# Hybrid attention and delta-rule layer on 8 cores: order of the hand-over loads, place of the value turns, engine of the value scaling

## The chip, the cores and the metric

The kernel runs on the 8 cores of one Trainium2 chip, with the same program on every core. A run's time is the device time of the slowest core, in microseconds (us). The profile is one execution, and its page and the traces below are of core 6, the slowest of that execution, unless another core is named.

## What is computed

The layer takes 1024 tokens of 1024 features behind 16 meta tokens. It runs two branches on the same normed rows and adds them through gates. The part that matters here is the second branch, a gated delta rule over 8 heads:

```python
A = jnp.where(strict, jnp.einsum('bhnid,bhnjd->bhnij', kb, k) * L, 0.0)
Tm = lax.linalg.triangular_solve(eye + A, jnp.broadcast_to(eye, A.shape), left_side=True, lower=True, unit_diagonal=True)
...
v_new = u_n - jnp.einsum('bhcd,bhde->bhce', w_n, S)
o = jnp.einsum('bhcd,bhde->bhce', qd_n, S) + jnp.einsum('bhij,bhje->bhie', att_n, v_new)
S = S * gl_n[..., None, None] + jnp.einsum('bhcd,bhce->bhde', kd_n, v_new)
...
m = jax.nn.sigmoid(ga) * ya + jax.nn.sigmoid(gb) * yb
return x + m @ w_out.astype(x.dtype)
```

The first branch (`ya`) is attention over the best 256 keys of each query, with its keys `ka`, values `va`, a bias band and a gate `za`.

## The kernel before

**Cores.** Each core owns 128 of the 1024 queries and repeats the projections of keys and values for all tokens before them, padded to 1040 rows. Nothing is exchanged between cores.

**First half, to about 407 us (`projections`).** A list `plan.fills` sets the order in which TensorE fills the 8 PSUM banks. Each bank is one output block of the input projection, and keys and values are made from a high and a low part of the weights (three matmuls, lines 88 to 90). ScalarE empties the banks. The convolved keys and values of the delta rule go to DRAM as `y`, the attention's keys and values as `ka` and `va`, the decay products as `U` and the small inverses as `X`. Four blocks of the query-side projection with 1 MB of weights each are "late": they are multiplied in the second half (`late_own`, line 97), and their weights pass through the two places of `own_raw`. Their loads are issued by `load_own` in `early_loads` (late blocks 0 and 1) and by `load_late` (2 and 3). Late block 2 may load only when the matmuls of late block 0 are done, since it takes the same place.

**Second half (`branches`).** `branches_plan` makes a list in which the delta rule's steps for tiles t of 128 tokens (0 to 8) are mixed with the attention's steps (`head`). Every engine walks the same list and does its own part of each item, in order, with semaphores between them. The items of a tile t are: `vt` (VectorE turns the 32x32 blocks of the values, line 1577, and scales them by `norm_k` in two halves, line 1583), `turn_x` (VectorE turns the inverse, line 1566), `kt` (TensorE turns the keys, line 1344), `Y5`, `Z`, `ZT`, `Y6`, `W6` (TensorE and VectorE or ScalarE widen the inverse from 32 to 128), `KS` (TensorE multiplies keys by the state, line 1428, then VectorE's `right_sides` makes the right sides from the scaled values, line 1607), `VN` (TensorE solves, line 1441), and `SKV` (TensorE updates the state's product, line 1448, and VectorE's `keep_state`, line 1618). The list's group of tile t holds `vt`, `turn_x` and `kt` of t and after them `KS`, `VN`, `SKV` of t - 1. The attention's items seen below are `vtr` (its values turned, line 1495), `row` and `band` (the bias), `qT` (its queries turned, line 1481), `logit` (TensorE line 1506, and VectorE's masked maximum, line 1701), `knorm` (line 1678) and `gate` with `gturn` (lines 1716 and 1537).

**Banks.** Items with an output take 5 banks in turn: an item waits until the item five places ahead of it in that list has been read.

**SyncE's queue.** All loads below are issued by SyncE, in the order in which the program writes them, each behind its own waits. Where the first half hands over to the second they stand in `first_loads`, `early_loads` and the beginning of `on_sync` in `branches`. `load_tokens` brings one tile of the delta rule's values (`yv`, four transfers whose rows are 32 elements, or 128 bytes, line 1187) and of its keys (`yk`, one transfer of 128-element rows, line 1189). `load_values` brings a quarter of `va` (line 1195), `load_key` one of `ka` (line 1250), `load_factors` a tile of `U` (line 1180) and `load_inverse` a tile of `X` (four transfers, line 1203). Places for `yv`, `vt`, `U` and `X` are two each (`RING`), for `yk` three.

**GpSimd.** In the second half it clears the places of `X` (line 1303) and adds the mask to the bias band (`near_keys`, line 1310, eight instructions). It is idle for the rest.

## Time and profile before

| what | us |
|---|---|
| median of the runs shown (2 runs, 627.45 and 649.02) | 638.23 |
| the profiled execution, its own time | 627.87 |
| its span on core 6, first to last instruction | 626.1 |
| spans of its eight cores | 614.3 to 626.1 |
| TensorE busy, of the span | 587.3 |
| VectorE busy | 454.1 |
| ScalarE busy | 293.4 |
| GpSimd busy | 158.1 |

The span and the profiled execution's time differ by 1.8 us, which lie around the instructions. The times of the trace are counted from the span's start, and one execution is what they show. The median of the two runs lies 10.4 us above the profiled one, because one of the two took 649.02.

### The profile page before, as it was taken

How to read it: one execution, taken by the hardware profiler on the slowest of the kernel's cores; microseconds unless marked ns; L12 is line 12 of the kernel's file. 1: busy time of each engine (PE TensorE's matmuls, PEld its weight loads, DVE VectorE, ACT ScalarE, POOL GpSimd, SP SyncE). 2: the span in 40 equal slices, each digit the busy share in tenths (PEclk: the TensorE clock that was granted, in tenths of full speed). 3: DMA queues.
4: the chain of work that ended last, by engine and by line, in shares of the span. 5: the costliest groups of instructions: out<-in, count | busy, mean ns of one | idle time of the engine just before them, and what ended most of it. 6: DMA issues, size and time to landing. Idle time of an engine off the chain costs nothing.

```text
span 626.1 us, 11132 instructions; the slowest of 8 cores (614.3 to 626.1 us)
## 1 busy us (share of the span) xinstructions
PE 587.3 (94%) x4399; PEld 527.0 (84%) x4399; DVE 454.1 (73%) x711; ACT 293.4 (47%) x627; POOL 158.1 (25%) x113
## 2 busy tenths in 40 slices
PE   3699999999999999999999999976897999998997
PEld 2598899999999999999999999964775878798643
DVE  3822468988985899988999999635649687766510
ACT  6636544666866741223222431143564496475600
POOL 1872218443442222223333334000005000000000
PEclk9999999999999999999999999987999699999999
DMA  8955049665859555973552649789488154744920
GB/s 199 294 127 146 8 80 277 180 142 181 255 129 296 142 153 116 202 198 96 148 163 70 201 149 252 164 278 282 109 176 173 35 113 79 210 156 140 352 80 34
DMA packets 153863, 103.03 MB, mean 165 GB/s; under 512 B 62308, under 2 KB 142396, under 8 KB 153740
## 3 DMA queue, kind: packets, MB, share of 16 engines
q1 hardware_dynamic: 136548, 82.04, 51.1%
q10 hardware_dynamic: 17264, 20.29, 9.5%
q8 instruction: 35, 0.57, 0.4%
q14 instruction: 16, 0.13, 0.1%
HBM read 80.04 MB, written 22.00 MB: 163 GB/s over the span
## 4 chain that ended last, share of the span: by engine, by line
PE 83%; DMA 5%; DVE 4%; ACT 3%; issue 2%; SPq 1%; POOL 1%; ACTq 0%; DVEq 0%
PE bank L88 15%; PE bank L90 15%; PE bank L89 15%; PE bank L97 13%; PE bank L1964 4%; PE bank L1441 3%; DMA own_raw<-in_w_in 3%; PE bank L709 3%; PE bank L1448 2%; PE bank L1428 2%; DMA xt<-in_x_hist 1%; DMA ka_dram<-stage 1%; PE bank L695 1%; PE bank L1488 1%; PE bank L1528 1%
## 5 line engine op out<-in xcount | busy, mean ns | idle before, releaser
L88 PE MATMUL bank<-h_high,w_high 128*128 128x352 f32 (+3 forms) x600 | 196.4, 327 | 0.0
L90 PE MATMUL bank<-h_high,w_low 128*128 128x352 f32 (+3 forms) x600 | 192.9, 321 | 0.0
L89 PE MATMUL bank<-h_low,w_high 128*128 128x352 f32 (+3 forms) x600 | 192.5, 321 | 0.0
L88 PEld LDWEIGHTS bank<-h_high,w_high 128*128 128x128 f32 (+1 forms) x600 | 112.5, 187 | 1.5 <-ACT early_free L764 1.0
L89 PEld LDWEIGHTS bank<-h_low,w_high 128*128 128x128 f32 (+1 forms) x600 | 112.4, 187 | 0.5
L90 PEld LDWEIGHTS bank<-h_high,w_low 128*128 128x128 f32 (+1 forms) x600 | 112.3, 187 | 0.2
L925 DVE SCALAR_TENSOR_TENSOR early_free<-early_free,cw 128x1040 f32<-128x1040 f32 x48 | 86.3, 1798 | 12.2 <-ACT early_free L802 11.0
L764 ACT ACTIVATE early_free<-bank 128x352 f32<-128x352 f32 (+3 forms) x77 | 32.4, 450 | 113.2 <-PE bank L90 98.9
L602 POOL CAST w_high<-w_raw 128x1024 fp32r<-128x1024 f32 x24 | 26.6, 1109 | 174.0 <-PE bank L90 168.4
L97 PE MATMUL bank<-own_raw,h_own 128*128 128x256 f32 x256 | 61.4, 395 | 3.5 <-DMA own_raw<-in_w_in 3.5
L604 POOL TENSOR_TENSOR w_low<-w_raw,w_high 128x1024 fp32r<-128x1024 f32 x24 | 62.2, 2590 | 2.0
L97 PEld LDWEIGHTS bank<-own_raw,h_own 128*128 128x128 f32 x256 | 50.3, 200 | 10.8 <-issue 3.7
L764 ACT ACTIVATE stage<-bank 128x352 f32<-128x352 f32 (+2 forms) x34 | 14.9, 437 | 58.8 <-PE bank L90 49.8
L903 DVE MAX8 top<-score 128x8 f32<-128x1040 f32 x32 | 39.7, 1241 | 0.7
L905 DVE MATCH_REPLACE8 score<-top,score 128x1040 f32<-128x1040 f32 x32 | 39.2, 1226 | 0.0
L1303 POOL MEMSET branch_space<- 128x1024 f32 x7 | 6.7, 952 | 121.8 <-PE bank L1389 69.8
L971 DVE TENSOR_TENSOR early_free<-early_free 72x124 f32<-72x124 f32 (+15 forms) x31 | 32.6, 1050 | 1.1
L969 DVE TENSOR_TENSOR early_free<-early_free 72x124 f32<-72x124 f32 (+15 forms) x31 | 31.0, 1000 | 0.8
L1776 ACT ACTIVATE branch_space<-bank,out_weight 128x128 f32<-128x128 f32 x72 | 19.7, 386 | 21.8 <-PE bank L1441 21.8
L1964 PE MATMUL bank<-branch_space 128*128 128x512 f32 x64 | 28.0, 593 | 0.5 <-ACT branch_space L1810 0.5
L206 POOL TENSOR_TENSOR h_low<-h,h_high 128x512 fp32r<-128x512 f32 (+1 forms) x18 | 23.6, 1340 | 16.6 <-ACT h_high L242 16.6
L1964 PEld LDWEIGHTS bank<-branch_space 128*128 128x128 f32 x64 | 11.9, 190 | 14.6 <-issue 14.6
(235 smaller groups left out, 955.2 us busy)
## 6 DMA issues: line engine op xcount, KB each, us to landing
own_raw<-in_w_in SPq DMA_DIRECT2D x22, 1024.0 KB, 11.5
w_raw<-in_w_in SPq DMA_DIRECT2D x24, 512.0 KB, 8.0
y_dram<-early_free ACTq DMA_DIRECT2D x16, 576.0 KB, 4.3
early_free<-grow_dram SPq DMA_DIRECT2D x8, 576.0 KB, 7.1
U_dram<-early_free ACTq DMA_DIRECT2D x8, 576.0 KB, 5.2
branch_space<-y_dram SPq DMA_DIRECT2D x36, 128.0 KB, 4.3
branch_space<-y_dram SPq DMA_DIRECT2D x9, 512.0 KB, 6.0
xt<-in_x_hist SPq DMA_DIRECT2D x8, 512.0 KB, 8.3
```

The lines of the kernel that those rows point to most:

```text
L88: nc.tensor.matmul(out, w_high, x_high, start=(k == 0), stop=False)
L89: nc.tensor.matmul(out, w_high, x_low, start=False, stop=False)
L90: last = nc.tensor.matmul(out, w_low, x_high, start=False, stop=(k == len(ws) - 1))
L97: last = nc.tensor.matmul(out, w, x, start=(k == 0), stop=(k == len(ws) - 1))
L604: nc.gpsimd.tensor_tensor(low, raw_w, high, ALU.subtract).then_inc(w_low_ready, 1)
L764: nc.scalar.activation(dst, src, func).then_inc(read_act, 1)
L903: nc.vector.max(top8[:], score[:]).then_inc(step, 1)
L905: nc.vector.match_replace(score[:], top8[:], score[:], PICKED).then_inc(step, 1)
L925: nc.vector.scalar_tensor_tensor(dst, src, w, dst, ALU.mult, ALU.add).then_inc(conved, 1)
L969: nc.vector.tensor_tensor(product_of, factor, final, ALU.mult).then_inc(solved, 1)
L971: nc.vector.tensor_tensor(below, below, product_of, ALU.subtract).then_inc(solved, 1)
L1964: last = nc.tensor.matmul(out[:], ws[:, k], xs[:, k], start=(k == 0), stop=(k == KD - 1))
```

## The change

There are four edits. (1) `load_tokens` is cut into `load_keys` (`yk`) and `load_new` (`yv`). At the hand-over the order of the loads becomes: keys of tile 0, `va` 0, late weights 0, keys of tile 1, `va` 1, `X` 0 and 1, late weights 1, `U` 1, values of tile 0, the small tables, `ka` 0, `va` 2, `ka` 1, late weights 2, `va` 3, values of tile 1, `ka` 2, `U` and `X` 2, `ka` 3, late weights 3, keys of tile 2. For later tiles the keys are loaded ahead of the values and each has its own waits. (2) In the list the item `vt` of tile t moves from the head of the group of tile t to behind `SKV` of that same group; tiles 0, 1 and 8 have places of their own. (3) VectorE now only turns the values. (4) The scaling is one instruction of 128x1024 on GpSimd (`scale_values`), and `VN` 0 and `right_sides` wait for it.

```diff
--- before.py
+++ after.py
@@ -1045,17 +1045,18 @@
         if t == NT // 2:
             delta += [[("gate_queries",)]]
         both = lambda what, when, n: [(what, n, g) for g in range(2)] if when else []
-        delta += [([("vt", t)] if now else []) + ([("turn_x", t + (t > 1))] if 0 < t < LAST else []) + both("kt", now, t),
-                  ([("own_queries",)] if before == SUMMED else []) + both("KS", before >= 1, before) + both("QS", before == LAST, LAST)]
+        delta += [([("turn_x", t + (t > 1))] if 0 < t < LAST else []) + both("kt", now, t),
+                  ([("own_queries",)] if before == SUMMED else []) + both("KS", before >= 1, before) + both("QS", before == LAST, LAST)
+                  + ([("vt", 0)] if t == 1 else [])]
         ahead = t + 1 if 1 <= t < LAST else None
         if t == 1:
             delta += [both("Y5", True, 1), both("VN", True, 0), [("Z", 1)] + both("ZT", True, 1), both("SKV", True, 0),
-                      [("Y6", 1)], [("turn_x", 2)] + both("Y5", True, 2)]
+                      [("vt", 1), ("Y6", 1)], [("turn_x", 2)] + both("Y5", True, 2)]
         else:
-            delta += [both("Y5", ahead, ahead), both("VN", before >= 0, before) + both("at", t == LAST, LAST)]
+            delta += [both("Y5", ahead, ahead), both("VN", before >= 0, before) + ([("vt", LAST)] + both("at", True, LAST) if t == LAST else [])]
         delta += [[("Z", ahead)] + both("ZT", True, ahead) if ahead else []]
         if t != 1:
-            delta += [both("SKV", 0 <= before < LAST, before)]
+            delta += [both("SKV", 0 <= before < LAST, before) + ([("vt", t)] if 2 <= t < LAST else [])]
         delta += [([("Y6", ahead)] if ahead else []) + ([("W6", t)] if now and t else [])]
     S = range(len(spans(T)))
     head = [[("q_norm",)], [("own", 0)]] + [[("vtr", 0, g)] for g in range(3)] + [[("turn_x", 0), ("own", 1)]]
@@ -1179,14 +1180,15 @@
     def load_factors(sp, t):
         sp.dma_start(U[:, t % RING], dram["U"][t].rearrange("h j i -> j h i")).then_inc(u_in[t % RING], 16)
 
-    def load_tokens(sp, t):
-
-        s, c = t % RING, slice(P * t, P * t + P)
+    def load_keys(sp, t):
+        sp.dma_start(yk[:, t % KEYS], dram["y"][0, :, :, P * t:P * t + P].rearrange("h p i -> p h i")).then_inc(yk_in[t % RING], 16)
+
+    def load_new(sp, t):
+
         for i in range(P // BLK):
             r, cols = slice(BLK * i, BLK * i + BLK), slice(P * t + BLK * i, P * t + BLK * i + BLK)
-            sp.dma_start(yv[r, s].rearrange("r h (d c) -> r (h d) c", c=BLK),
-                         dram["y"][1, :, :, cols].rearrange("h (d r) c -> r (h d) c", r=BLK)).then_inc(yv_in[s], 16)
-        sp.dma_start(yk[:, t % KEYS], dram["y"][0, :, :, c].rearrange("h p i -> p h i")).then_inc(yk_in[s], 16)
+            sp.dma_start(yv[r, t % RING].rearrange("r h (d c) -> r (h d) c", c=BLK),
+                         dram["y"][1, :, :, cols].rearrange("h (d r) c -> r (h d) c", r=BLK)).then_inc(yv_in[t % RING], 16)
 
     def load_values(sp, f):
         if f == KA - 1:
@@ -1205,19 +1207,20 @@
     def first_loads(sp):
 
         saves.wait_y(sp)
-        load_tokens(sp, 0)
+        load_keys(sp, 0)
+        load_values(sp, 0)
 
     def early_loads(sp, save_inverse, load_own):
 
         save_inverse(sp)
         load_own(saves.plan.in_slots)
-        load_tokens(sp, 1)
-        load_factors(sp, 1)
+        load_keys(sp, 1)
+        load_values(sp, 1)
         load_inverse(sp, 0)
         load_inverse(sp, 1)
         load_own(saves.plan.in_slots + 1)
-        load_values(sp, 0)
-        load_values(sp, 1)
+        load_factors(sp, 1)
+        load_new(sp, 0)
         sp.wait_ge(saves.step, HIDE_STEPS)
         sp.dma_start(bias_sb[:], rel_bias).then_inc(tables_loaded, 16)
         sp.dma_start(table_sb[:], table).then_inc(tables_loaded, 16)
@@ -1229,12 +1232,15 @@
                                  w.rearrange("l d -> d l")).then_inc(nw_loaded, 16)
 
     def on_sync(sp):
-        def load(t):
+        def load_tile_keys(t):
             wait_filled(sp, ("kt", t - RING, 1))
             if t > KEYS:
                 sp.wait_ge(ks_made, step_no(t - KEYS - 1, 1))
+            load_keys(sp, t)
+
+        def load_tile_new(t):
             sp.wait_ge(v_turned, t - RING + 1)
-            load_tokens(sp, t)
+            load_new(sp, t)
 
         def load_level(t):
             left(sp, t - RING)
@@ -1250,18 +1256,20 @@
             sp.dma_start(kT[:, f], dram["ka"][f]).then_inc(k_in[f], 16)
 
         saves.wait_projected(sp)
+        load_key(0)
         load_values(sp, 2)
-        load_key(0)
         load_key(1)
         load_late(2)
         load_values(sp, 3)
+        load_new(sp, 1)
         load_key(2)
+        load_level(2)
         load_key(3)
-        load_level(2)
         load_late(3)
+        load_tile_keys(2)
         read(sp, ("row",))
         sp.dma_start(dram["band"], row_sb[:]).then_inc(row_saved, 16)
-        load(2)
+        load_tile_new(2)
         sp.wait_ge(row_saved, 16)
         wait_filled(sp, ("vtr", KA - 1, 2))
         for h in range(H):
@@ -1269,7 +1277,8 @@
             sp.dma_start(band_rev[:, h], src).then_inc(rev_loaded, 16)
         for t in range(3, NT):
             load_level(t)
-            load(t)
+            load_tile_keys(t)
+            load_tile_new(t)
         saves.wait_outputs(sp, ("za", "zb", "ga", "gb"))
         sp.dma_start(zb[:].rearrange("p h d -> p (h d)"), dram["zb"]).then_inc(gates_loaded, 16)
         sp.dma_start(gate, dram["za"]).then_inc(gates_loaded, 16)
@@ -1296,6 +1305,11 @@
         nc.gpsimd.affine_select(out=flip[:], in_=flip[:], compare_op=ALU.not_equal, fill=1.0,
                                 base=1 - P, pattern=[[1, P]], channel_multiplier=1).then_inc(made, 1)
 
+        def scale_values(t):
+            at = vt[:, t % RING]
+            pool.wait_ge(v_turned, t + 1)
+            nc.gpsimd.tensor_tensor(at, at, norm_k[:, t].unsqueeze(2).to_broadcast([P, H, P]), ALU.mult).then_inc(v_scaled, 1)
+
         def zero_blocks(t):
 
             if t + RING < NT:
@@ -1309,7 +1323,8 @@
                 for h in range(H):
                     nc.gpsimd.tensor_tensor(band[:, h], hidden[:, NEAR:T], band[:, h], ALU.add).then_inc(near_ready, 1)
 
-        walk({"kt": lambda t, g: zero_blocks(t) if (t, g) == (0, 1) else None, "Y6": zero_blocks, "band": near_keys})
+        walk({"kt": lambda t, g: zero_blocks(t) if (t, g) == (0, 1) else None, "Y6": zero_blocks, "band": near_keys,
+              "vt": scale_values})
 
     def on_tensor(pe):
         def job(*key):
@@ -1435,7 +1450,7 @@
             else:
                 saves.wait_read(pe, projected[BANKS + 1 + g])
                 pe.wait_ge(x_turned, 1)
-                pe.wait_ge(v_scaled, 2)
+                pe.wait_ge(v_scaled, 1)
             for h in group(g):
                 x = rhs[:, h] if t else vt[:, 0, h]
                 last = nc.tensor.matmul(slot(h), W[t % TURNED][:, h], x, start=True, stop=True)
@@ -1576,11 +1591,6 @@
                 dve.wait_ge(vn_made, 2)
             nc.vector.transpose(vt[:, s].rearrange("p h i -> p (h i)"),
                                 yv[:, s].rearrange("p h i -> p (h i)")).then_inc(v_turned, 1)
-            dve.wait_ge(v_turned, t + 1)
-            for g in range(2):
-                at = vt[:, s, 4 * g:4 * g + 4]
-                scale = norm_k[:, t, 4 * g:4 * g + 4].unsqueeze(2).to_broadcast([P, 4, P])
-                nc.vector.tensor_tensor(at, at, scale, ALU.mult).then_inc(v_scaled, 1)
 
         def keep_y5(t, a):
             s, b = t % RING, second_of(a)
@@ -1602,7 +1612,7 @@
 
         def right_sides(t, g):
             dve.wait_ge(ks_made, step_no(t - 1, g))
-            dve.wait_ge(v_scaled, step_no(t, g))
+            dve.wait_ge(v_scaled, t + 1)
             for h in group(g):
                 last = nc.vector.scalar_tensor_tensor(rhs[:, h], slot(h), neg_here[:, t, h:h + 1], vt[:, t % RING, h],
                                                       ALU.mult, ALU.add)
```

SyncE, from the load of late weights 0 to the bias table. `y_dram` with 32x32x32 is values of the delta rule, with 128x8x128 keys; `own_raw` is late weights. Before:

```order
L451 DMA own_raw<-in_w_in 128x8x256
L1187 DMA branch_space<-y_dram 32x32x32 x4
L1189 DMA branch_space<-y_dram 128x8x128
L1180 DMA branch_space<-U_dram 128x8x128
L1203 DMA branch_space<-X_dram 32x8x32 x8
L451 DMA own_raw<-in_w_in 128x8x256
L1195 DMA branch_space<-va_dram 128x1040 x2
L1222 DMA branch_space<-in_rel_bias 32x8
```

And the same stretch of SyncE in the changed kernel:

```order
L451 DMA own_raw<-in_w_in 128x8x256
L1184 DMA branch_space<-y_dram 128x8x128
L1197 DMA branch_space<-va_dram 128x1040
L1205 DMA branch_space<-X_dram 32x8x32 x8
L451 DMA own_raw<-in_w_in 128x8x256
L1181 DMA branch_space<-U_dram 128x8x128
L1190 DMA branch_space<-y_dram 32x32x32 x4
L1225 DMA branch_space<-in_rel_bias 32x8
```

The values (of tile 1 before, of tile 0 now) moved from the first place behind late weights 0 to the last one ahead of the tables, and one quarter of `va` left the stretch for an earlier place.

SyncE, from the last small table to `U` 2, with late weights 2 in the middle. Before:

```order
L1228 DMA branch_space<-in_k_norm_w 64x1 x2
L1195 DMA branch_space<-va_dram 128x1040
L1250 DMA branch_space<-ka_dram 128x1040 x2
L451 DMA own_raw<-in_w_in 128x8x256
L1195 DMA branch_space<-va_dram 128x1040
L1250 DMA branch_space<-ka_dram 128x1040 x2
L1180 DMA branch_space<-U_dram 128x8x128
```

The same stretch of SyncE in the changed kernel:

```order
L1231 DMA branch_space<-in_k_norm_w 64x1 x2
L1256 DMA branch_space<-ka_dram 128x1040
L1197 DMA branch_space<-va_dram 128x1040
L1256 DMA branch_space<-ka_dram 128x1040
L451 DMA own_raw<-in_w_in 128x8x256
L1197 DMA branch_space<-va_dram 128x1040
L1190 DMA branch_space<-y_dram 32x32x32 x4
L1256 DMA branch_space<-ka_dram 128x1040
L1181 DMA branch_space<-U_dram 128x8x128
```

The same three loads of 520 KB stand ahead of late weights 2; the values of tile 1 now stand two places behind it.

VectorE, from `keep_state` of tile 1 (line 1618 before, 1628 now) to the first masked maxima of the attention. Before (the row after the last one is `right_sides` of tile 2, line 1607):

```order
L1618 SCALAR_TENSOR_TENSOR branch_space<-branch_space,whole,bank 128x128 x8
L1685 COPY branch_space<-bank 128x512
L1678 SCALAR_TENSOR_TENSOR branch_space<-branch_space 128x1040
L1685 COPY branch_space<-bank 128x512
L1678 SCALAR_TENSOR_TENSOR branch_space<-branch_space 128x1040
L1577 STREAM_TRANSPOSE branch_space<-branch_space 128x1024
L1583 TENSOR_TENSOR branch_space<-branch_space,norm_k 128x512 x2
L1566 STREAM_TRANSPOSE branch_space<-branch_space 128x1024
L1701 ISA branch_space,branch_rest<-bank,score 128x400
L1701 ISA branch_rest 128x1
L1701 ISA branch_space,branch_rest<-bank,score 128x400
L1701 ISA branch_rest 128x1
```

The same stretch of VectorE in the changed kernel, where the last row is `right_sides` of tile 2:

```order
L1628 SCALAR_TENSOR_TENSOR branch_space<-branch_space,whole,bank 128x128 x8
L1592 STREAM_TRANSPOSE branch_space<-branch_space 128x1024
L1695 COPY branch_space<-bank 128x512
L1688 SCALAR_TENSOR_TENSOR branch_space<-branch_space 128x1040
L1695 COPY branch_space<-bank 128x512
L1688 SCALAR_TENSOR_TENSOR branch_space<-branch_space 128x1040
L1581 STREAM_TRANSPOSE branch_space<-branch_space 128x1024
L1711 ISA branch_space,branch_rest<-bank,score 128x400
L1711 ISA branch_rest 128x1
L1711 ISA branch_space,branch_rest<-bank,score 128x400
L1711 ISA branch_rest 128x1
L1617 SCALAR_TENSOR_TENSOR branch_space<-bank,neg_here,branch_space 128x128 x8
```

The turn of the values (1577, now 1592) moved up behind `keep_state`, and it is now tile 2 that is turned there instead of tile 3; the two scalings are gone from VectorE.

## Rows read from the trace of the kernel before

**Rows 1.** Spans and mean granted TensorE clock of two cores.

```profile
core 5: 614.3 us, clock 0.992
core 6: 626.1 us, clock 0.978
```

**Rows 2.** Wait of TensorE for the gate, core 6: total, times, longest.

```profile
PE bank L1537 <- DVE branch_space L1716: 1.5, 1, 1.5
```

**Rows 3.** Timeline, TensorE, core 6, hand-over: start, length, engine, line; in brackets idle before.

```profile
407.47 3.62 PE L97 MATMUL bank<-own_raw,h_own 128*128 128x256 f32 x16
...
414.52 2.08 PE L1495 MATMUL bank<-consts,branch_space 128*16 128x128 f32 x9 [3.43 <-DMA branch_space<-va_dram]
...
424.06 0.66 PE L1481 MATMUL bank<-consts,branch_space 128*128 128x128 f32 x4
...
428.24 6.70 PE L97 MATMUL bank<-own_raw,h_own 128*128 128x256 f32 x16 [3.53 <-DMA own_raw<-in_w_in]
```

**Rows 4.** Timeline, ScalarE and VectorE, core 6, hand-over.

```profile
413.35 0.21 ACT L1819 ACTIVATE branch_rest<-branch_rest 128x8 f32<-128x8 f32 x1
...
419.68 0.15 DVE L1656 TENSOR_SCALAR branch_space<-branch_space 128x1 f32<-128x1 f32 x1 [8.53 <-DMA branch_space<-in_k_norm_w]
```

**Rows 5.** Timeline, SyncE's queue, core 6: the issuing of loads.

```profile
381.01 12.13 SPq L1187 DMA_DIRECT2D branch_space<-y_dram  x4
...
402.56 0.48 SPq L451 DMA_DIRECT2D own_raw<-in_w_in  x1
...
408.45 1.32 SPq L1228 DMA_DIRECT2D branch_space<-in_k_norm_w  x2
...
411.96 0.44 SPq L451 DMA_DIRECT2D own_raw<-in_w_in  x1
```

**Rows 6.** Core 5: issue and landing of late weights 2, its matmuls; last row core 6, line 451, four loads.

```profile
409.70 0.38 SPq L451 DMA_DIRECT2D own_raw<-in_w_in  x1
...
DMA to landing us min/median/max: 11.5/11.5/11.5
...
421.36 5.38 PE L97 MATMUL bank<-own_raw,h_own 128*128 128x256 f32 x16 [4.13 <-DMA own_raw<-in_w_in]
...
DMA to landing us min/median/max: 6.9/11.1/16.1
```

**Rows 7.** Windows, core 6: length, busy PE, PEld, DVE, ACT, POOL, clock, DMA share, GB/s.

```profile
519.60:525.00 5.40, 5.21 (x87) 4.53 (x86) 3.65 (x14) 2.79 (x8) 0.00 (x0) 1.00 0.66 103
...
486.00:496.00 10.00, 10.00 (x84) 8.84 (x84) 5.96 (x17) 4.56 (x12) 0.00 (x0) 0.51 0.01 3
```

**Rows 8.** Timeline, VectorE then TensorE, core 6, 477 to 490 us.

```profile
477.62 1.24 DVE L1577 STREAM_TRANSPOSE branch_space<-branch_space 128x1024 f32<-128x1024 f32 x1
478.89 1.82 DVE L1583 TENSOR_TENSOR branch_space<-branch_space,norm_k 128x512 f32<-128x512 f32 x2
...
481.80 0.53 DVE L1701 CUSTOM_DVE_ANT_0 branch_space<-bank,score 128x400 f32<-128x400 f32 x1
...
482.45 1.06 PE L1416 MATMUL bank<-branch_space 32*32 32x32 f32 x32 [3.21 <-issue]
...
486.65 3.78 PE L1441 MATMUL bank<-branch_space 128*128 128x128 f32 x16
```

**Rows 9.** Groups by line and form, GpSimd, core 6: busy us, mean ns.

```profile
L604 POOL TENSOR_TENSOR w_low<-w_raw,w_high 128x1024 fp32r<-128x1024 f32 x24 | 62.2, 2590 | 2.0
...
L1310 POOL TENSOR_TENSOR branch_space<-score,branch_space 128x256 f32<-128x256 f32 x8 | 7.4, 962 | 2.0 <-DVE branch_space L1685 2.0
```

**Rows 10.** Timeline, VectorE then TensorE, core 6, 547 to 566 us.

```profile
547.51 1.24 DVE L1577 STREAM_TRANSPOSE branch_space<-branch_space 128x1024 f32<-128x1024 f32 x1
...
551.30 2.16 DVE L1607 SCALAR_TENSOR_TENSOR branch_space<-bank,neg_here,branch_space 128x128 f32<-128x128 f32 x8
...
563.59 1.29 DVE L1583 TENSOR_TENSOR branch_space<-branch_space,norm_k 128x512 f32<-128x512 f32 x2
...
554.23 2.05 PE L1441 MATMUL bank<-branch_space 128*128 128x128 f32 x16
```

## The prediction

> **What bounds the kernel now.** I read the spans of the cores first, then TensorE's waits, then the timelines around the longest of them. The cores run the same program and end up to 11.8 us apart, the slowest with the lowest clock [rows 1], so what counts is what the slow cores lose. The first half is full on TensorE and the change hardly touches it. In the second half TensorE is busy for nine tenths of the time, and its idle time sits in a few places.
>
> The first place is the hand-over. Late block 0 is multiplied at 407.47 us, then TensorE waits 3.43 us for a quarter of `va`, runs on to the turn of the queries at 424.06 (0.66 us), and then waits 3.53 us for late weights 2 until 428.24 [rows 3]. Part of the road to 424 us is also VectorE's: it stood 8.53 us behind the small table of the key norm, until 419.68, although ScalarE had its own part of that step done at 413.56 (413.35 and 0.21) [rows 4]. SyncE explains the late landings: the four transfers of 32-element rows for tile 1 held its queue for 12.13 us, and the key norm's table was issued only at 408.45 [rows 5]. Late weights 2 were issued at 411.96 [rows 5], right behind the end of late block 0 at 411.09 (407.47 and 3.62), which it has to wait for, and landed 16.1 us later, the longest landing of core 6's four [rows 6]. On core 5 the same load was issued at 409.70 and took 11.5 us [rows 6]. Core 6 still had a backlog then: TensorE was waiting for `va` 0 until 414.52 [rows 3].
>
> The second place is at 479 to 496 us. TensorE waits 3.21 us until 482.45; the profile calls it issue, but the item's second bank is that of the first masked maximum, which VectorE starts at 481.80 and ends at 482.33 [rows 8]. Behind that wait the clock falls: from 486 to 496 us the granted clock is 0.51 on average, almost wholly its lower level of 1.2 GHz, and the solve at 486.65 takes 3.78 us [rows 7, 8].
>
> The third is the gate: 1.5 us of waiting for line 1716 [rows 2], which stands directly behind a scaling of values [rows 10].
>
> **The change, part by part.** The sum is made for core 6 against the profiled execution's 627.87 us (span 626.1 and 1.8 around it).
>
> *Loads at the hand-over.* `va` 0 is issued ahead of late weights 0, at about 375 us by its place in front of the 381.01 of the next values [rows 5], so its 3.43 us wait goes. The turned inverse and the tables come with less ahead of them, so VectorE passes the key norm when ScalarE lets it, at about 413.6 instead of 419.68. With both gone TensorE reaches late block 2 at about 424.06 + 0.66 - 5.4 = 419.3 us: VectorE is 6.1 us earlier, of which I count 5.4, as the order of the banks then holds TensorE a little. That is not when it starts, because late weights 2 are late next. They can't be issued earlier than 411.96, as late block 0 ends when it did. I expect them to land as on core 5, 11.5 us later, at 423.5, since the queue ahead of them now holds the same three loads of 520 KB and no backlog behind late weights 1 and two quarters of `va`. That is 4.7 us earlier than 428.24. Bounds: nothing gained (16.1 us again), and 428.24 - 419.3 = 8.9 us, if they land in 7.3 us (core 6's shortest landing of such a load was 6.9 [rows 6]). The values cost most: one tile takes 5.40 x 0.66 = 3.6 us of all 16 DMA engines for 512 KB [rows 7]. The change doesn't make them cheaper, but the tile that is needed late goes behind late weights 2. I take 4.7 us, the middle one. Late block 2 itself took 6.70 us on core 6 and 5.38 on core 5 behind a wait of 4.13 [rows 3, 6]; a wait of 4.2 (423.5 - 419.3) is like core 5's. I take 0.7 of the 1.3 us, with bounds 0 and 1.3. The values of tiles 0 and 1 are now turned later than they were, and both are wanted far behind late block 2.
>
> *Scaling off VectorE.* Of 18 instructions on VectorE the two ahead of the first maxima count in full, 1.82 us, as VectorE is busy without a gap there [rows 8]: TensorE's 3.21 us wait becomes 1.4. The turn itself stays ahead of the maxima, one tile lower. The two ahead of the gate's step give 1.29 us [rows 10]. At the other tiles TensorE has its own work meanwhile, and I take 0.5 us for all. Together 3.6 us, with bounds 1.3 and 5.
>
> *Clock at 486 to 496 us.* At the full clock the same work takes 0.51 x 10 = 5.1 us, so 4.9 us are lost there. The waits of 1.5 us for the gate [rows 2] are followed by no such drop on core 6, which speaks for getting all back. Against it, the stretch from 482 to 486 us holds only small products, which stays so. I take 1.6 us, a third, with bounds 0 and 4.9.
>
> *Scaling on GpSimd.* The step is 128x1024 with two inputs. The nearest row, line 604, takes 2590 ns on average for as many elements, and four of line 1310's 962 ns make 3.85 us [rows 9]; these are my bounds, and I take 2.6, the row of the same size. It now lies between the turn and `right_sides`. The tightest tile that I find is 6: the turn starts at 547.51 and takes 1.24, GpSimd is done at 551.4, and `right_sides` started at 551.30 and took 2.16 [rows 10]. It ends 0.1 us later, at 553.6, and the solve starts at 554.23, so nothing is lost. At 3.85 us it would end at 554.8 and cost 0.6 us there and about as much at two other tiles. GpSimd's other work is pushed back: the clearing of an `X` place by 2.6 us, which is wanted a whole tile later, and the mask additions by the same, while the maxima want one of the eight at a time.
>
> The Trainium skill, GPSIMD Engine Reference, section 8 (Key points), speaks against this edit: GpSimd shares its SBUF interfaces with VectorE, and the two contend where VectorE reads two inputs from SBUF. The trace agrees: the pair of scalings took 1.82 us beside the mask additions and 1.29 elsewhere [rows 8, 10]. Section 3.1 (Elementwise) of that page has 4497 ns for 2048 elements, so an estimate of 2.25 us for 1024; with it the sum would stay as it is.
>
> *Later loads.* Values of tile t now wait until tile t - 2 is turned, a group later than before. That puts the loads of the gates and of the last weights about 10 us later in SyncE's queue. The first of them is wanted at the gate's step, some 10 us behind its landing, so I count nothing.
>
> *The sum.* 4.7 + 0.7 + 3.6 + 1.6 = 10.6 us, and 627.87 - 10.6 = 617.3. The fast cores gain less at the hand-over: core 5's 614.3 us would lose 3.6 and some clock, and stays below core 6. The median of the two runs is no base for this, as one of them took 649.02 us; 617.3 stands against runs like the profiled one.
>
> **Rivals.** *(B) Late weights 2 don't come earlier.* They are issued at the same time, with a tile of values in 128-byte rows close behind them, and 16.1 us of landing were seen although the loads behind them were large ones. Then only VectorE's 3.6 us and some clock remain: 627.87 - 3.6 - 0.5 = 623.8. Against it stands core 5's 11.5 us.
>
> *(C) They come as soon as TensorE wants them, and the clock holds.* 8.9 + 1.3 + 3.6 + 4.9 = 18.7 us, or 609.2. For it speaks that the loads ahead of them are only 1.5 MB, against it core 5's 11.5 us.
>
> *(D) SyncE is held at the values of tile 0: slower.* They now stand behind late weights 1 and `U` 1. If their four transfers hold the queue for 12.13 us again, as those of tile 1 did behind late weights 0, and begin at about 396 us (an estimate: late weights 1 were issued at 402.56 behind such a hold, and would go out between 391 and 396 without it [rows 5]), SyncE is free at 408. Seven small loads and three of 520 KB lie between that and late weights 2, 0.66 us of issuing each by the key norm's two in 1.32 [rows 5], 6.6 in all: issue at 414.6, 2.7 us late, and landing 16.1 us behind at 430.7. TensorE loses 2.5 us on 428.24 and about as much again in clock for the longer idle time, and VectorE's 3.6 us are lost with it if they fall into a stretch that the loads bound: 627.87 + 5.0 = 632.9, or 629.3 if they don't; I take 631. It decides from about 9 us of holding (411.96 - 6.6 - 396); below that the tables and weights are in time. Core 6's queue was held with loads of 1 MB in front of it, and here there would be one and a half.
>
> *(E) GpSimd's step is what `right_sides` waits for,* at 3.85 us or more: about 2 us back, 619 to 621. The two tight tiles bear it, the others do not.
>
> **How the numbers follow.** The forecast (A) has 0.50, B 0.20, C 0.13, D 0.09, E 0.08. The predicted time is A's, 617.3 us. A by itself reaches from 612 to 622. For 8 in 10 the range goes down to 609, C's time, and up to 629, so that B and E and part of D are inside. A difference of 2%, 12.6 us, is about what a measurement of this kernel can tell from no change. Below 615.3 lie C and the lower part of A (0.25): 0.38 for faster. Above 640.4 lies only a D that is worse than worked out: 0.03. The rest, 0.59, is within 2%.
>
> **What would show it.** Right: no wait of TensorE for `va`; VectorE's step of the key norm at about 413.6; late weights 2 issued within 1 us of late block 0's end and landing in 11 to 12 us; the wait ahead of the 32x32 products near 480 us at 1.4 us; the gate's wait near 0.2 us; GpSimd's scaling at 2.4 to 3.3 us and no wait of `right_sides` above 0.5 us. Wrong: an issue of the values of tile 0 that takes over 9 us, late weights 2 issued at 414 or later, or landing 16 us later, or a new wait of VectorE for GpSimd ahead of line 1617 of the changed kernel.

## The result, and the profile after it

The changed kernel takes 629.3 us (median of 37) against 627.6 us for the kernel before (median of 35; two of them were known at the forecast); the ratio is 1.0034, 95% interval 1.0018 to 1.0050. It is slightly slower, where I had forecast 617.3 us. In part of the executions of either kernel the cores of one die show a lower granted clock and take longer; the ratios leave these executions out, and where most were of that kind I give the mean span of the other die's four cores and the mean of the slowest of the four, with standard errors, over the executions in which the mean clock of the four was 0.96 or more. The profiled execution took 631.03 us. The spans of its cores, first (per core: time from first to last instruction, mean granted clock of TensorE):

```profile
core 0: 616.2 us, clock 0.986
...
core 5: 628.2 us, clock 0.980
core 6: 619.1 us, clock 0.985
core 7: 629.2 us, clock 0.981
```

Before, core 6 had taken 626.1 us and was the slowest [rows 1]; it now ends at 619.1, and core 7 at 629.2. So the change helps some cores and harms others, and the time is the slowest one's. Core 7 took 615.5 us before. It now reaches the first solve 8.1 us later, and loses 5.6 us more behind it. SyncE's queue on core 7 shows why the first part is lost (start, time held, line, transfer, number of transfers):

```profile
395.99 0.39 SPq L451 DMA_DIRECT2D own_raw<-in_w_in  x1
396.42 0.58 SPq L1181 DMA_DIRECT2D branch_space<-U_dram  x1
397.05 10.17 SPq L1190 DMA_DIRECT2D branch_space<-y_dram  x4
407.26 2.39 SPq L1225 DMA_DIRECT2D branch_space<-in_rel_bias  x1
...
411.80 1.21 SPq L1231 DMA_DIRECT2D branch_space<-in_k_norm_w  x2
...
415.65 1.30 SPq L451 DMA_DIRECT2D own_raw<-in_w_in  x1
```

The four transfers of tile 0's values held the queue for 10.17 us, and late weights 2 were issued at 415.65, some 4 us after late block 0 had ended (before, on core 6: 411.96 [rows 5]). Issue and landing both come late, and so does the key norm's table. VectorE and TensorE of that core (with the idle time before an instruction and what ended it in brackets):

```profile
419.37 0.15 DVE L1666 TENSOR_SCALAR branch_space<-branch_space 128x1 f32<-128x1 f32 x1 [7.67 <-DMA branch_space<-in_k_norm_w]
...
420.70 1.45 PE L1510 MATMUL bank<-consts,branch_space 128*16 128x128 f32 x6 [3.85 <-DVE branch_space L1678]
...
430.62 5.39 PE L97 MATMUL bank<-own_raw,h_own 128*128 128x256 f32 x16 [5.96 <-DMA own_raw<-in_w_in]
```

TensorE waits 3.85 us for a copy that stands behind the key norm, then 5.96 us for late weights 2, until 430.62; core 7 of before had started late block 2 at 421.91. The values of tile 0 held SyncE for 7.56 us (core 3) to 10.86 us (core 5), late weights 2 were issued at 409.0 to 415.7 us, and late block 2 began at 417.4 on core 3 and at 430.6 on core 7. The wait of 3.43 us for `va` [rows 3] is gone on every core.

Cores 0, 3 and 6 reach late block 2 about 9 us earlier than they did, yet core 6 ends 7.0 us earlier and cores 0 and 3 end 6.1 and 5.5 us earlier, since the part behind it became longer. TensorE of core 6, where VectorE had to turn `X` of tile 3 first:

```profile
453.10 0.69 PE L1431 MATMUL bank<-branch_space 32*32 32x32 f32 x32 [3.11 <-DMA branch_space<-X_dram]
...
452.99 1.25 DVE L1581 STREAM_TRANSPOSE branch_space<-branch_space 128x1024 f32<-128x1024 f32 x1 [12.65 <-DMA branch_space<-X_dram]
```

Two of VectorE's instructions on core 0 take far longer than in the kernel before, where the first takes 1.30 us and the second 0.69:

```profile
464.61 2.58 DVE L1688 SCALAR_TENSOR_TENSOR branch_space<-branch_space 128x1040 f32<-128x1040 f32 x1
...
464.19 1.90 POOL L1311 TENSOR_TENSOR branch_space<-branch_space,norm_k 128x1024 f32<-128x1024 f32 x1 [20.24 <-DVE branch_space L1592]
...
551.72 1.90 POOL L1311 TENSOR_TENSOR branch_space<-branch_space,norm_k 128x1024 f32<-128x1024 f32 x1 [12.90 <-DVE branch_space L1592]
...
551.76 2.41 DVE L1726 TENSOR_TENSOR branch_space<-branch_space,branch_rest 128x512 f32<-128x512 f32 x1
...
554.31 0.63 PE L1552 MATMUL bank<-consts,branch_space 128*128 128x128 f32 x4 [1.84 <-DVE branch_space L1726]
```

Both run beside GpSimd's scaling. I come back to them below.

**The stretches behind the hand-over.** To compare kernels whose hand-overs differ, I took from each core's timeline of TensorE the starts of the nine solves (line 1456), of the first product of the keys with the state (KS 1), and of the turn of the gate. Times in us between them:

| Kernel, core | solve 1 to KS 1 | KS 1 to solve 2 | solve 2 to 3 | 3 to 4 | 4 to 5 | 5 to 6 | 7 to gate | gate to solve 8 | solve 1 to 9 |
|---|---|---|---|---|---|---|---|---|---|
| before, 5 | 20.5 | 3.8 | 21.7 | 17.2 | 16.8 | 16.1 | 11.6 | 4.6 | 138.3 |
| before, 6 | 22.0 | 3.8 | 21.7 | 19.5 | 16.6 | 16.1 | 11.6 | 4.6 | 141.9 |
| after, 0 | 21.9 | 5.2 | 21.3 | 19.2 | 17.7 | 15.0 | 12.0 | 6.2 | 144.6 |
| after, 6 | 20.3 | 8.1 | 23.7 | 19.5 | 17.7 | 15.0 | 12.0 | 4.6 | 147.0 |
| after, 7 | 20.3 | 5.5 | 21.3 | 21.4 | 17.7 | 15.0 | 12.0 | 4.6 | 143.9 |

Over the eight cores the last column is 138.3 to 141.9 before (139.5 on average) and 140.5 to 147.3 after (144.0).

On the two slowest cores, 5 and 7, the largest loss behind the first solve is between solves 3 and 4: 21.4 us, where both had 17.2 before. TensorE waits there for the masked maxima and then goes on at the lower clock. Core 7 (the last row is the window from 500 to 505 us, with the granted clock, 0.50, third from the end):

```profile
498.73 1.51 PE L1521 MATMUL bank<-branch_space,branch_rest 64*128 64x384 f32 x2 [1.37 <-DVE branch_rest L1711]
...
503.22 3.24 PE L1443 MATMUL bank<-branch_space 128*128 128x128 f32 x16
...
500.00:505.00 5.00, 5.00 (x21) 3.86 (x21) 3.07 (x9) 3.36 (x10) 1.07 (x2) 0.50 1.01 195
```

A wait of 1.36 us in the same place on core 4 was followed by no such drop (17.6 us), so what decides between the two is open.

### The profile page after: what moved, and what is told of

Same layout as the page of the kernel before. It is cut to its first block, busy times and chain, and to the rows that moved or that the text cites. A ratio compares the mean times of both kernels' runs of the same rounds, so it can differ in the third digit from the quotient of the medians.

```text
span 629.2 us, 11121 instructions; the slowest of 8 cores (615.3 to 629.2 us)
## 1 busy us (share of the span) xinstructions
PE 584.9 (93%) x4399; PEld 525.2 (83%) x4399; DVE 446.2 (71%) x693; ACT 293.6 (47%) x627; POOL 172.7 (27%) x122
## 4 chain that ended last, share of the span: by engine, by line
PE 82%; DVE 5%; DMA 5%; ACT 3%; issue 2%; SPq 2%; POOL 1%; ACTq 0%; DVEq 0%
PE bank L88 15%; PE bank L90 15%; PE bank L89 15%; PE bank L97 13%; PE bank L1974 4%; PE bank L1456 3%; PE bank L709 3%; DMA own_raw<-in_w_in 2%; DMA xt<-in_x_hist 2%; PE bank L1443 2%; PE bank L1463 1%; PE bank L695 1%; PE bank L1543 1%; DVE branch_space L1628 1%; PE bank L1528 1%
## 5 line engine op out<-in xcount | busy, mean ns | idle before, releaser
L97 PE MATMUL bank<-own_raw,h_own 128*128 128x256 f32 x256 | 59.6, 387 | 6.0 <-DMA own_raw<-in_w_in 6.0
L1311 POOL TENSOR_TENSOR branch_space<-branch_space,norm_k 128x1024 f32<-128x1024 f32 x9 | 17.1, 1896 | 118.7 <-DVE branch_space L1592 118.7
L314 PE MATMUL bank<-consts,xn 128*128 128x128 f32 (+1 forms) x72 | 14.7, 374 | 11.1 <-DVE xn L272 11.1
```

The costliest lines, as they stand in the source:

```text
L97: last = nc.tensor.matmul(out, w, x, start=(k == 0), stop=(k == len(ws) - 1))
```

## The experiments

Seventeen kernels ran, in five groups (1 to 4, 5 to 8, 9 to 12, 13 to 16, and 17); the kernels of a group shared a chip and its runs of the kernel before. For groups two to four the table has spans of four cores, beside the same cores of the kernel before.

| Run | what it is | result |
|---|---|---|
| 1 | scaling on GpSimd alone | ratio 0.9965 (0.9940 to 0.9991) |
| 2 | changed, scaling back on VectorE | ratio 1.0216 (1.0179 to 1.0254) |
| 3 | changed, old loads | ratio 1.0021 (0.9998 to 1.0044) |
| 4 | changed, values 0 at their old place | ratio 0.9977 (0.9951 to 1.0004) |
| | before, group 2, cores 0 to 3 | 620.4±0.6, slowest 624.8±0.7 |
| 5 | changed, values 1 behind level 2 | 622.5±1.1, 626.2±0.9 |
| 6 | changed, turns 2 to 8 back | 617.7±0.3, 622.1±0.4 |
| 7 | 4, 5 and 6 together | 616.9±0.9, 619.3±0.8 |
| 8 | run 1 and `va` 0 first | 617.5±1.3, 621.8±1.1 |
| | before, group 3, cores 0 to 3 | 619.6±0.5, slowest 624.5±0.5 |
| 9 | changed, level 3 ahead of the band | 620.1±1.2, 625.3±1.4 |
| 10 | 7 and 9 | 612.9±0.7, 616.4±1.1 |
| 11 | 8, scaling of tile 7 behind the gate product | 614.6±0.4, 619.0±0.6 |
| 12 | 10 and that edit | 610.9±0.7, 614.0±0.6 |
| | before, group 4, cores 4 to 7 | 624.5±0.5, slowest 630.1±0.6 |
| 13 | changed kernel | 628.1±0.5, 635.2±0.9 |
| 14 | changed, two of GpSimd's scalings later | 624.6±0.4, 630.4±0.8 |
| 15 | changed loads, all scaling on VectorE | 627.6±1.1, 633.6±1.1 |
| 16 | run 12 again | 614.8±0.7, 619.7±1.1 |
| 17 | 14, one product later | read by its stretches |

**Run 1, scaling alone**, in the kernel before. The first lines go from `values`, the others are walked by GpSimd at the same items of the list.

```diff
-            dve.wait_ge(v_turned, t + 1)
-            for g in range(2):
-                at = vt[:, s, 4 * g:4 * g + 4]
-                scale = norm_k[:, t, 4 * g:4 * g + 4].unsqueeze(2).to_broadcast([P, 4, P])
-                nc.vector.tensor_tensor(at, at, scale, ALU.mult).then_inc(v_scaled, 1)
...
+        def scale_values(t):
+            at = vt[:, t % RING]
+            pool.wait_ge(v_turned, t + 1)
+            nc.gpsimd.tensor_tensor(at, at, norm_k[:, t].unsqueeze(2).to_broadcast([P, H, P]), ALU.mult).then_inc(v_scaled, 1)
```

> The kernel before with the scaling of turned values on GpSimd, loads and turns at their old places. If taking 18 scalings off VectorE is worth what I summed (3.6 us and some clock), this is 2 to 4 us faster than the kernel before (ratio 0.993 to 0.997), the wait near 480 us falls from 3.2 to about 1.4 us and late block 2 starts where it did (421 to 429 us). If GpSimd's scaling is what costs the 4 to 6 us behind late block 2, it is 3 to 5 us slower (ratio 1.005 to 1.008) and VectorE waits for it at the right sides.

The first theory holds: 2.2 us (0.0035 of 627.6) faster. TensorE's wait near 480 us went from 3.21 us [rows 8] to 1.3 us, as on core 2:

```profile
475.75 0.69 PE L1422 MATMUL bank<-branch_space 32*32 32x32 f32 x32 [1.32 <-issue]
```

Cores 0 to 3 take 19.8 us from solve 2 to 3 (21.7 on core 5 of before), 15.0 from 5 to 6 (16.1), but 12.0 from 7 to the gate (11.6).

**Run 2, the reverse**, adds the removed lines to the changed kernel.

> The changed kernel with the scaling back on VectorE, behind each turn; loads and turns at their new places. If the scaling on GpSimd is the good part of the change, this is 2 to 4 us slower than the changed kernel (ratio to the kernel before 1.007 to 1.010). If it is the costly part, this is at the kernel before or below (0.995 to 1.000). Late block 2 starts as late on the slow cores as in the changed kernel (426 to 431 us) either way.

Both numbers missed: 11.4 us slower than the changed kernel. From solve 4 to 5 cores 0, 4 and 7 need 26.5 or 26.6 us (19.1 to 20.7 on the others, 17.7 in the changed kernel). On core 0 TensorE waits 1.55 us for a masked maximum there, and its granted clock is 0.63 and 0.64 in the two windows around solve 5:

```profile
512.00:526.00 14.00, 12.45 (x78) 9.72 (x77) 7.53 (x20) 5.96 (x15) 0.95 (x1) 0.63 0.44 85
526.00:540.00 14.00, 14.00 (x163) 12.42 (x163) 4.34 (x14) 6.45 (x18) 0.00 (x0) 0.64 0.14 39
```

With the turn behind the state's update, 1.3 us more of VectorE's time there goes with 1.4 to 8.9 us more of TensorE's. So the scaling can't be costed without the turn's place.

**Run 3, old loads with the rest of the change.**

> The changed kernel with the loads in their old order (turns behind the state's update, scaling on GpSimd). If the loads of the hand-over are what costs (SyncE held by the values of tile 0), this is 3 to 6 us faster than the changed kernel: ratio to the kernel before 0.993 to 0.998, late block 2 no later than 429 us on any core. If the loss sits behind late block 2, in the new place of the turns, it is no faster than the changed kernel (1.003 or more).

It missed: 0.8 us below the changed kernel, inside the intervals. And run 3 against run 1 is the move of the turns by itself: 0.0056 of 627.6, 3.5 us slower. From solve 1 to 9 cores 0 to 3 take 140.2 to 142.7 us, in run 1 135.7 to 137.8. It goes in three places: solve 2 to 3 (21.3 us on most of these cores, 19.8 in run 1), gate to solve 8 (6.2 and 4.6), and solve 4 to 5 (17.7 and 16.6). The last is the easiest to read. Core 2 of run 3 and then of run 1, VectorE:

```profile
499.56 2.16 DVE L1620 SCALAR_TENSOR_TENSOR branch_space<-branch_space,whole,bank 128x128 f32<-128x128 f32 x8 [0.20 <-PE bank L1455]
501.63 1.24 DVE L1584 STREAM_TRANSPOSE branch_space<-branch_space 128x1024 f32<-128x1024 f32 x1
502.79 0.54 DVE L1703 CUSTOM_DVE_ANT_0 branch_space<-bank,score 128x400 f32<-128x400 f32 x1
```

```profile
501.58 2.16 DVE L1619 SCALAR_TENSOR_TENSOR branch_space<-branch_space,whole,bank 128x128 f32<-128x128 f32 x8 [0.20 <-PE bank L1454]
503.65 0.57 DVE L1702 CUSTOM_DVE_ANT_0 branch_space<-bank,score 128x400 f32<-128x400 f32 x1
```

In run 1 the first masked maximum follows the state's update at once. In run 3 the turn of 1.24 us stands between them, and TensorE, whose next logits need a bank that a maximum empties, is 1.1 us later at KS 4. This cost has nothing to do with the loads.

**Run 4, values 0 first.**

```diff
         load_keys(sp, 0)
+        load_new(sp, 0)
         load_values(sp, 0)
...
         load_factors(sp, 1)
-        load_new(sp, 0)
```

> The changed kernel with the values of tile 0 issued at their old place, ahead of the first quarter of va. If SyncE held at the values of tile 0 is the cause on the slow cores, the tables and late weights 2 are issued when asked for (by 412 us on every core), late block 2 starts at 417 to 424 us on every core, and the time is 4 to 7 us below the changed kernel's (ratio to the kernel before 0.992 to 0.997). If the loss is behind late block 2, late block 2 comes earlier too but the ratio stays at 1.000 or above.

Late weights 2 were issued at 409.4 to 412.2 us on seven cores (414.8 on core 3, against what I expected), and late block 2 began at 416.8 to 423.3 us on all eight. On core 7:

```profile
372.11 5.55 SPq L1190 DMA_DIRECT2D branch_space<-y_dram  x4
...
399.70 2.71 SPq L1225 DMA_DIRECT2D branch_space<-in_rel_bias  x1
...
411.44 0.38 SPq L451 DMA_DIRECT2D own_raw<-in_w_in  x1
...
421.86 3.69 PE L97 MATMUL bank<-own_raw,h_own 128*128 128x256 f32 x16 [2.88 <-DMA own_raw<-in_w_in]
```

At its old place the same load holds SyncE 5.55 us (10.17), with only the keys of its tile close in front. The time fell by 3.6 us (0.0057). That shows the place of these values as a cause, and the holding goes with it. Against run 3, with the old loads, it is 0.0044 or 2.8 us faster: with this one place mended the new order does gain. But core 7 came to late block 2 8.8 us earlier than in the changed kernel, so some 5 us were lost again: KS 1 to solve 2 took up to 11.5 us, on core 0, which is now the slowest.

**Run 5, values 1 behind level 2.**

```diff
         load_values(sp, 3)
-        load_new(sp, 1)
         load_key(2)
         load_level(2)
+        load_new(sp, 1)
```

> The changed kernel with the values of tile 1 issued behind U and X of tile 2, not ahead of them. Theory 1: they held SyncE for 8 to 12 us and X of tile 2 landed at 453 us, so VectorE's turn of it and with it the second solve came late; then the stretch from the end of late block 3 to the second solve falls from 5 to 8 us to about 3.8 us as in the kernel before, and the time is 2 to 3 us below the changed kernel's (ratio to before 0.998 to 1.001). Theory 2: the values of tile 1 themselves are what comes late; then this makes the second solve later still and the ratio is 1.005 or more.

Theory 1 falls, as I had worded it: 3.8 to 5.9 us ahead of solve 2, and the spans are no lower. I had misread the row. The turn that waits at 453 us in the changed kernel is the fourth of its line: it is `X` of tile 3, whose transfers were issued at 443.55, at the end of SyncE's list.

**Run 6, turns 2 to 8 back** at the head of each tile's group.

```diff
-        delta += [([("turn_x", t + (t > 1))] if 0 < t < LAST else []) + both("kt", now, t),
+        delta += [([("vt", t)] if now and t >= 2 else []) + ([("turn_x", t + (t > 1))] if 0 < t < LAST else []) + both("kt", now, t),
...
-            delta += [both("SKV", 0 <= before < LAST, before) + ([("vt", t)] if 2 <= t < LAST else [])]
+            delta += [both("SKV", 0 <= before < LAST, before)]
```

> The changed kernel with the turns of tiles 2 to 8 at their old places, ahead of each group; tiles 0 and 1, the loads and the scaling on GpSimd stay changed. If a turn behind the state's update holds up what VectorE does next (the solve-to-solve stretches were some 3 us longer in sum in the third run than in the first), the time is 2.5 to 4 us below the changed kernel's: ratio to before 0.997 to 0.999, and first solve to ninth takes 140 to 141 us instead of 144. If the turns cost nothing, it stays at 1.002 to 1.005.

2.7 us below the kernel before, more than I expected. Solves 4 to 6 are at run 1's distances again (16.6 and 15.0 us), and solve 8 follows the gate by 4.6 us. The last column is 136.0 and 137.0 us on cores 0 and 2, and 140 to 142 on the two that wait for `X` of tile 3. Run 6 is run 1 plus the changed loads; each is 2.7 to 2.9 us below its kernel before in mean span, so on balance the loads bring nothing.

**Runs 7 and 8.** Run 7 joins the edits of 4, 5 and 6. Run 8 is run 1's kernel with one load moved:

```diff
         load_tokens(sp, 0)
+        load_values(sp, 0)
...
-        load_values(sp, 0)
         load_values(sp, 1)
```

> The changed kernel with three of its parts taken back: turns of tiles 2 to 8 at their old places, values of tile 0 ahead of va, values of tile 1 behind U and X of tile 2. If the three are separate costs that add (3.5, 3 and 2 to 3 us), the ratio to before is 0.988 to 0.991, about 619 to 621 us. If they are one loss seen three times (the slow core's clock), it is 0.995 or more.

> The first run's kernel (scaling on GpSimd, all else as before) with only the first quarter of va moved ahead, as in the changed kernel. If that load alone carries the hand-over's gain, the wait of 3.4 us for it goes and the ratio falls from 0.9965 to 0.990 to 0.994; if late weights 2 bound late block 2 anyway, it stays at 0.996 to 0.998.

Run 7's slowest core is 5.5 us below before, 0.991 of it, at the edge of what I expected, with 5.8 to 10.4 us ahead of solve 2: the sum was held back there. Run 8 took 2.9 us off the mean and 3.0 off the slowest, like run 1 (2.9 and 3.3 on the same cores): the first quarter of `va` alone buys nothing that shows, as late weights 2 are what late block 2 waits for.

**Run 9, level 3 ahead of the band.**

```diff
         load_tile_keys(2)
+        load_level(3)
         read(sp, ("row",))
...
         for t in range(3, NT):
-            load_level(t)
+            if t > 3:
+                load_level(t)
```

> The changed kernel with U and X of tile 3 issued ahead of the band's save, the values of tile 2 and the band's reading. The fifth run left the second solve late, so it was not X of tile 2 but X of tile 3 that VectorE waits for, at the end of SyncE's row of issues. Theory 1: with tile 3's X issued some 15 us earlier, the stretch from the first product with the state to the second solve is 3.7 to 3.9 us on every core (5 to 8 in the changed kernel), and the time is 1.5 to 3 us below the changed kernel's (ratio to before 0.998 to 1.001). Theory 2: SyncE's row moves the wait to the next thing in it (the band or the values of tile 2), then the ratio stays at 1.003 or above.

KS 1 to solve 2 is 3.8 us on every core. On core 1 SyncE issues `X` of tile 3 at 438.14 (5 us earlier than core 6 of the changed kernel, not 15), and VectorE turns it 7 us ahead of the right sides of tile 1, which stand behind it:

```profile
438.14 2.17 SPq L1205 DMA_DIRECT2D branch_space<-X_dram  x4
440.35 0.47 SPq L1272 DMA_DIRECT2D band_dram<-branch_space  x1
...
442.35 1.25 DVE L1583 STREAM_TRANSPOSE branch_space<-branch_space 128x1024 f32<-128x1024 f32 x1 [2.42 <-DMA branch_space<-X_dram]
449.71 2.16 DVE L1619 SCALAR_TENSOR_TENSOR branch_space<-bank,neg_here,branch_space 128x128 f32<-128x128 f32 x8 [6.12 <-PE bank L1445]
```

So that wait was for `X` of tile 3. In time the run is level with before within the errors; the changed kernel did not run in that group.

**Runs 10, 11 and 12.** The edit of run 11, which only moves when GpSimd starts:

```diff
 def scale_values(t):
             pool.wait_ge(v_turned, t + 1)
+            if t == LAST - 1:
+                pool.wait_ge(mixed_step, 2)
```

> The seventh run's kernel (turns of tiles 2 to 8 at their old places, values of tile 0 ahead of va, values of tile 1 behind U and X of tile 2) with tile 3's U and X issued ahead of the band as well. If the seventh run's waits of 5 to 10 us ahead of the second solve were X of tile 3 alone, first solve to ninth falls from 140 to 146 us to 136 to 138, and the ratio to before is 0.983 to 0.988 (616 to 620 us). If late block 3 or the values of tile 1 take its place, the ratio is 0.990 or more.

> The eighth run's kernel (scaling on GpSimd, first quarter of va ahead, all else as before), with GpSimd's scaling of tile 7 waiting until VectorE has multiplied the gate. If VectorE's product of the gate took 2.41 us instead of 0.69 because GpSimd's scaling ran beside it, it takes 0.7 us here, TensorE's wait at the gate falls from 1.8 us to 0.1 to 0.2, and right_sides of tile 7 waits for nothing; the time is 1.5 us below the eighth run's. If the product is slow by itself or for another reason, it stays at 2.4 us and nothing changes.

> The tenth run's kernel with the eleventh's edit: the parts of the change that pay (scaling on GpSimd, first quarter of va ahead, values of tile 1 behind late weights 2), without those that cost. If the costs add, 1.5 us below the tenth run: ratio to before 0.981 to 0.986. If the clock or another core takes it back, no difference to the tenth run.

In run 10 KS 1 to solve 2 fell to 3.8 to 5.2 us (5.8 to 10.4 in run 7), and the slowest core is 8.1 us below before (0.987). The sum from solve 1 to 9 is 135.4 and 136.9 us on two cores and 140 on the other two, which lose 3 to 5 us between solves 2 and 3. There TensorE waits 2.99 us (core 2) and 2.70 us (core 3) ahead of the product of the bias band. The profile calls it issue, but by the kernel that product waits for the eight loads of the band, which stand behind `X` of tile 3 and the values of tile 2 in SyncE's queue. Core 2:

```profile
446.86 4.97 SPq L1278 DMA_DIRECT2D branch_space<-band_dram  x8
...
459.29 2.04 PE L1491 MATMUL bank<-branch_space 128*128 128x512 f32 x2 [2.99 <-issue]
```

The granted clock of core 2 is 0.50 from 460 to 465 us. So the next item of the queue seems to have become the one that is wanted first; no run moved it alone. In run 11 VectorE's product of the gate, on core 1:

```profile
549.47 0.69 DVE L1719 TENSOR_TENSOR branch_space<-branch_space,branch_rest 128x512 f32<-128x512 f32 x1
552.30 2.16 DVE L1610 SCALAR_TENSOR_TENSOR branch_space<-bank,neg_here,branch_space 128x128 f32<-128x128 f32 x8 [2.14 <-POOL branch_space L1304]
...
550.30 3.75 POOL L1304 TENSOR_TENSOR branch_space<-branch_space,norm_k 128x1024 f32<-128x1024 f32 x2 [29.43 <-DVE branch_space L1719]
```

0.69 us for 2.41. VectorE does wait 2.14 us for GpSimd ahead of the right sides, but TensorE doesn't: solve 7 to the gate is 10.2 or 10.3 us on every core (12.0), the next stretch stays at 4.6. In time the run is 5.0 us below before in the mean and 5.5 in the slowest core, where run 8 was 2.9 and 3.0 below. Run 12 has all of it: 8.7 us off the mean span, 10.5 off the slowest core (0.983); run 16, the same kernel in the next group, 9.7 and 10.4. Both are as expected.

**Runs 13 to 17.** Run 13 is the changed kernel, here 3.6 us above before in mean span and 5.1 in the slowest core, somewhat more than expected. Run 14 is the changed kernel with two of GpSimd's scalings made to wait, that of tile 7 as above and that of tile 2 (run 17 has 3 in place of 2):

```diff
+            if t == 2:
+                pool.wait_ge(k_normed, 2)
```

> The changed kernel as it is, as the base for the next three on the same chip: ratio to before 1.002 to 1.005, first solve to ninth 140 to 147 us.

> The changed kernel with GpSimd's scaling of tile 2 waiting for VectorE's second product of the keys, and that of tile 7 for its product of the gate. If the two run slower because GpSimd runs beside them (2.58 us for 1.30, 2.41 for 0.69), both are at their short times here, the stretch from the second to the third solve is 1 us shorter (20.0 to 20.3 for 21.3), that from the seventh solve to the gate's turn 1.7 shorter (10.3 for 12.0), and the time is 2 to 3 us below the changed kernel's: ratio 0.998 to 1.000. If the place of the turn alone is the cost, the first of the two stretches stays at 21.3 us.

> The kernel before with the changed loads and, as these need it, the turns of tiles 0 and 1 at their new places; all scaling on VectorE, the other turns at their old places. If the loads gain what I had summed (4.7 and 0.7 us on the slow cores), the ratio is 0.990 to 0.993. If SyncE's issues take it back (late weights 2 late on some cores, X of tile 3 late on the fast ones), it is 0.998 to 1.003.

> The twelfth run's kernel once more, beside the changed kernel on the same chip. By the cores of the undisturbed die it was some 10 us below the kernel before: ratio 0.982 to 0.986. If that was the chip, it is 0.99 or more.

> The fourteenth run's kernel with GpSimd's scaling of tile 2 waiting for VectorE's third product of the keys, not the second. All four of these products are at 1.3 us. If the scaling beside them is part of what makes the stretch from second to third solve 21.3 us, it falls to 20.0 to 20.4 us on cores that do not wait for X of tile 3. If the place of the turn alone makes it, it stays at 21.1 to 21.3 us.

Run 14 is 3.5 us below the changed kernel in mean span, 4.8 in the slowest core, level with before. The gate's part came as expected. The part of tile 2 did not: its scaling then began beside the next of VectorE's four products of the keys, which took 2.62 us. Run 17 waits one product longer, so that all four take 1.3 us; core 5:

```profile
469.27 1.30 DVE L1692 SCALAR_TENSOR_TENSOR branch_space<-branch_space 128x1040 f32<-128x1040 f32 x1
...
472.56 1.24 DVE L1596 STREAM_TRANSPOSE branch_space<-branch_space 128x1024 f32<-128x1024 f32 x1
473.72 0.65 DVE L1699 COPY branch_space<-bank 128x512 f32<-128x512 f32 x1
474.30 1.28 DVE L1692 SCALAR_TENSOR_TENSOR branch_space<-branch_space 128x1040 f32<-128x1040 f32 x1
```

and solve 2 to 3 is 19.3 to 20.1 us on cores 1, 3, 4 and 5, for 21.1 to 21.3 in the changed kernel and in run 14 on most cores (the other four of run 17 show 21.5 or 21.6, with solve 2 itself at 3.65 us or more instead of 2.16). TensorE's idle time ahead of the 32x32 products went from 1.63 us to 0.33:

```profile
474.43 0.66 PE L1363 MATMUL bank<-consts,branch_space 128*128 128x128 f32 x4 [0.77 <-DVE branch_space L1699]
...
479.12 0.69 PE L1435 MATMUL bank<-branch_space 32*32 32x32 f32 x32 [0.34 <-issue]
```

The 0.77 us ahead of line 1363 stay; that copy stands behind the turn. So in this stretch the collision costs 1.3 us. The 0.8 us of the place do not show in the sum: run 1, with the turns at their old places, has 19.8 us here, no less than run 17.

Run 15 missed: 3.1 us above before in mean span. But it does not isolate the loads. With all scaling on VectorE, tile 1's lies ahead of a copy that TensorE waits 1.84 us for, and solve 1 to KS 1 takes 21 to 24 us (20.5). Run 6 against run 1 is the cleaner pair.

## Why the prediction was wrong, step by step

The runs give this balance: the scaling by itself gained 2.2 us (run 1; I had 3.6 and 1.6 for the clock), the move of the turns lost 3.5 (run 3 against run 1; I had nothing), and the loads lost 0.8, not clear of nothing (the changed kernel against run 3; I had a gain of 5.4).

**Loads at the hand-over, -4.7 us: wrong on the slow cores.** "Landing as on core 5, 11.5 us later" counted only what lay ahead of late weights 2 in the DMA engines. What decided on the slow cores was my rival D: SyncE held at the values of tile 0. It had a price of 631 us and a chance of 0.09; the time came to 629.3. That the two lie so close is in part luck: D knew nothing of the turns, and of the 3.1 us by which core 7 ends behind the slowest core of before (core 6), 1.1 lie ahead of the first solve and 2.0 behind it. D asked for about 9 us of holding; core 7 had 10.17, core 5 10.86. Its issue at 414.6 was 415.65, its start of late block 2 at 430.7 was 430.62. I gave it 0.09 although the only row with such transfers behind large loads had 12.13 us [rows 5]. On cores 0, 3 and 6 the step came true and more: late block 2 began at 417 to 419 us. I had summed for one core, and which core is slow changed.

**Late block 2's own time, -0.7 us**: about 3.7 us at the full clock on cores 0, 3 and 6 (6.70 on core 6 before [rows 3]), more than I had summed; 5.39 on core 7 behind its long wait, as on core 5 of before (5.38 [rows 6]).

**Scaling off VectorE, -3.6 us.** The first maxima's part held to 0.1 us: 3.21 us of wait became 1.3 with the turns in place (I had 1.4), and 1.6 with them moved. The other tiles gave 1.0 us (solve 5 to 6), I had 0.5. At the gate I had a gain of 1.29 us and it became a loss of 0.3: TensorE waits 1.84 us there (1.5 [rows 2]).

**Clock, -1.6 us: mis-sized, no gain was seen.** In run 1 the wait shrank to 1.3 us, yet solve 3 behind it still took 3.78 us on all of cores 0 to 3, as on core 6 of before [rows 8], and the granted clock of core 2 was 0.69 from 478 to 488 us. So the length of that wait alone does not make the drop; TensorE also waits again 1.73 us for the next maximum in run 1, where five cores of before had 1.1 to 1.2.

**Scaling on GpSimd costs nothing: wrong in kind.** It took 1.90 us, below both my bounds, so rival E did not come. But I looked for the cost at `right_sides`, behind the scaling, and it lay beside it. VectorE's gate product started at 551.76, GpSimd's scaling ran from 551.72 to 553.62, and the product ended at 554.17, 0.55 us after it, as if it had stood until GpSimd was through. The product of the keys at 464.61 fits the same. Turns (1.20 us) and masked maxima (0.53), which ran beside a scaling in other tiles, were not slower. The Trainium skill, SBUF — State Buffer, "SBUF: two separate sides", says that the port pair the two engines share is an exclusive lock: a VectorE instruction with two SBUF inputs and a GpSimd instruction that reads SBUF block each other for a whole instruction. The trace agrees: the two slow ones read both inputs from SBUF, the maxima read one from a bank, the turns have one. The prediction had cited the neighbouring rule and seen the pair of scalings at 1.82 us beside the mask additions and 1.29 elsewhere [rows 8, 10], but put no price on it and did not ask which of VectorE's instructions would stand beside the new one. The price: 1.7 us ahead of the gate and 1.3 at tile 2. A further 1.6 us on some cores (gate to solve 8, 6.2 for 4.6) go with the gate's wait of 1.8 us where the turns are moved as well: there the products with the state took 3.29 us in place of 1.95; the granted clock from 554 to 558 us was 0.64 on core 0, and 1.00 in the same steps of core 7. No core of runs 11, 12, 14, 16 and 17, which lack that wait, has the longer stretch, and of runs 1, 6, 7, 8 and 10, which have the wait but the turns at their old places, one core in forty has it.

**The turn "stays ahead of the maxima, one tile lower": too quick.** Run 3 shows its price, 3.5 us: 1.1 between solves 4 and 5, where VectorE turns values ahead of the maximum that TensorE wants; 1.3 to 1.5 between solves 2 and 3, the collision of tile 2, which came in with the new place of the turn; and 1.6 from the gate to solve 8. TensorE's waits for line 1711 are 1.9 to 3.3 us in the changed kernel (line 1701 before: 1.2 to 1.8). And the stretch of 21.4 us between solves 3 and 4, in which the slow cores lost most behind the first solve, is seen only with the turns moved: in before and in the nine runs that have them at their old places (1, 6, 7, 8, 10, 11, 12, 15, 16) no core is above 19.5 us. I never costed that move; I had costed the scaling, which moved with it.

**"The values of tiles 0 and 1 are wanted far behind", "later loads: nothing": wrong.** The values are wanted late, but the four issues of tile 1's held SyncE 8.8 to 12.0 us between late weights 2 and everything behind it. `X` of tile 3 is the last of that row. VectorE's turn of it waited 8.8 to 12.7 us for it on every core (3.9 to 6.6 before), and KS 1 to solve 2 became 4.3 to 8.1 us (3.8 before); TensorE's own wait for it was longest on core 6 (3.1 us), where the hand-over had been early. In the kernel before it was issued no earlier (452.76 on core 6), but then it was wanted later. Run 9, which only issues it earlier, has 3.8 us on every core.

What stays open: why four such transfers take 5.5 us to issue in one place and 10 to 12 in another. The rows show that more is under way ahead of the long ones; no run varied that alone. In run 5 the four of tile 1, behind `U` and `X` of tile 2, held SyncE only 4.2 to 5.9 us; the changed kernel did not run beside it, so what that is worth by itself is not shown. Nor is it known what lowers TensorE's clock on some cores and not on others behind waits of the same length.

## What to carry to other kernels

A load's place in a queue is priced twice: by what it delays in the DMA engines, and by how long the issuing engine stands at it, which for the 128-byte rows here was 2.2 to 15.1 us for half a megabyte. List everything behind it in that queue, down to the first item that will be wanted earlier once the change works. When work moves to GpSimd, list VectorE's instructions that will run beside it and read both inputs from SBUF; a wait that starts GpSimd 0.8 us later gave back 1.7 us. And do the sum for each core that could become the slowest, not for the one that was.

## What was not expected of the hardware

- Four transfers of the same form (128 KB each) hold SyncE 2.4 to 6.2 us as the first of the hand-over, and 7.3 to 15.1 us right behind loads of 0.5 and 1 MB.
- VectorE's 128x512 product of two SBUF operands: 0.69 us alone, 2.41 beside GpSimd's scaling; its 128x1040 product 1.30 and 2.58.
- GpSimd's 128x1024 product with one operand repeated along the row took 1.90 us each of nine times, where line 604's two full operands take 2.59.
